# A block of mixers with grouped experts: gathered tokens packed by expert into 512 places, read at register addresses

**Profiler page.** One profiled execution on the slowest core, in us unless ns is written; L12 is line 12 of the kernel. 1 busy time (PEld: TensorE's weight loads), 2 busy tenths in 40 slices (PEclk: granted clock), 3 DMA queues, 4 the chain that ended last, 5 costly groups with the idle time before them and its releaser, 6 DMA issues.

```text
span 1627.9 us, 23954 instructions
## 1 busy us (share of the span) xinstructions
PE 1565.2 (96%) x9663; PEld 1220.4 (75%) x9663; DVE 1033.9 (64%) x1603; ACT 650.7 (40%) x927; POOL 0.2 (0%) x4
## 2 busy tenths in 40 slices
PE   6999899999999998999999999999999999999998
PEld 3788656766787875567667868977647788989998
DVE  3667744423795377544237969449857664699886
ACT  3445332322573343223225763424234442354443
POOL 0000000000000000000000000000000000000000
PEclk9999999999999999999999999999999999999999
DMA  9977798888998597987888973325713333645540
GB/s 351 307 232 244 281 347 332 321 336 326 364 339 289 183 352 280 359 335 300 343 323 363 343 256 104 109 79 202 250 60 91 104 117 125 211 154 183 182 156 27
DMA packets 188245, 393.12 MB, mean 241 GB/s; under 512 B 11365, under 2 KB 102232, under 8 KB 174824
## 3 DMA queue, kind: packets, MB, share of 16 engines
q1 hardware_dynamic: 186462, 390.21, 66.9%
q10 hardware_dynamic: 1674, 1.38, 0.3%
HBM read 390.52 MB, written 1.05 MB: 241 GB/s over the span
## 4 chain that ended last, share of the span: by engine, by line
PE 82%; DMA 7%; DVE 6%; ACT 3%; issue 1%; ACTq 0%; SPq 0%; DVEq 0%
PE bank L718 10%; PE bank L1143 8%; PE bank L1705 8%; PE bank L1170 4%; PE bank L1206 4%; PE bank L1448 4%; PE bank L745 4%; PE bank L1156 4%; PE bank L1716 4%; DMA ring<-in_moe_w_up_dram 3%; PE bank L1239 3%; PE bank L762 3%; PE bank L1224 2%; PE bank L923 2%; PE bank L864 2%; PE bank L778 2%
## 5 line engine op out<-in xcount | busy, mean ns | idle before, releaser
L2717 DVE TENSOR_TENSOR parts<-ring,parts 128x2048 fp32r<-128x2048 f32 x84 | 191.7, 2291 | 169.5 <-ACT parts L2015 169.0
L1803 ACT ACTIVATE work<-bank 128x256 f32<-128x256 f32 (+3 forms) x228 | 99.4, 448 | 366.8 <-PE bank L718 58.1
L2015 ACT ACTIVATE parts<-ring 128x2048 fp32r<-128x2048 f32 x84 | 160.4, 1920 | 154.1 <-DMA ring<-in_moe_w_up_dram 49.5
L718 PE MATMUL bank<-hh,ring 128*128 128x256 f32 x640 | 141.5, 380 | 2.3 <-ACT work L1803 1.8
L718 PEld LDWEIGHTS bank<-hh,ring 128*128 128x128 f32 x640 | 120.6, 190 | 21.4 <-issue 5.8
L1143 PE MATMUL bank<-parts 128*128 128x512 f32 x576 | 132.5, 391 | 0.0
L1705 PE MATMUL bank<-parts 128*128 128x256 f32 x1056 | 128.6, 284 | 2.2 <-DVE parts L3346 2.2
L1705 PEld LDWEIGHTS bank<-parts 128*128 128x128 f32 x1056 | 127.6, 192 | 3.0 <-issue 3.0
L1143 PEld LDWEIGHTS bank<-parts 128*128 128x128 f32 x576 | 107.7, 188 | 27.2 <-issue 4.9
L1170 PE MATMUL bank<-ring,work 128*64 128x512 f32 x512 | 113.4, 595 | 5.6 <-DMA ring<-in_moe_w_up_dram 5.6
L3301 DVE TENSOR_TENSOR parts<-ring,parts 128x2048 fp32r<-128x2048 f32 x37 | 84.8, 2292 | 14.2 <-ACT parts L2328 13.6
(11 more groups left out here) (386 smaller groups left out, 2672.9 us busy)
## 6 DMA issues: line engine op xcount, KB each, us to landing
ring<-in_moe_w_gate_dram SPq DMA_DIRECT2D x64, 1024.0 KB, 9.4
ring<-in_moe_w_up_dram SPq DMA_DIRECT2D x64, 1024.0 KB, 6.0
ring<-in_moe_w_down_dram SPq DMA_DIRECT2D x64, 1024.0 KB, 9.1
ring<-in_ada_w_dram SPq DMA_DIRECT2D x48, 1024.0 KB, 8.7
ring<-in_w_in_dram SPq DMA_DIRECT2D x32, 1024.0 KB, 5.9
ring<-in_w_mod_dram SPq DMA_DIRECT2D x24, 1024.0 KB, 7.3
ring<-in_w_up_dram SPq DMA_DIRECT2D x22, 1024.0 KB, 5.1
ring<-in_gla_w_in_dram SPq DMA_DIRECT2D x12, 1024.0 KB, 8.8
```

The costliest lines, as they stand in the source:

```text
L718: ins = pe.matmul(ps[:, 0:n], w[:, k, m * P:(m + 1) * P], rhs(k), start=k == 0, stop=k == kt - 1)
L1803: act.activation(dst, view, func, **kw).then_inc(tiles.taken, 1)
L2015: act.activation(moe_w[:, i % 3, 0, :], ring[:, g % RING, :], ACT.Identity)\
L2717: dve.tensor_tensor(moe_w[:, i % 3, 1, :], ring[:, (MOE_AT[layer] + AT[n, kind, half, 0]) % RING, :], moe_w[:, i % 3, 0, :].bitcast(F32), ...
```

**Old kernel.**

| | before |
|---|---|
| time, median of 3 (range) | 1632.86 us (1630.31 to 1633.09) |
| profiled execution, its span | 1629.92 us, 1627.9 us |
| TensorE (PE) busy | 1565.2 us, 96% |
| VectorE (DVE) busy | 1033.9 us, 64% |
| ScalarE (ACT) busy | 650.7 us, 40% |
| ring loads (queue q1) | 390.21 MB, 66.9% of 16 engines' span |
| chain that ended last | PE 82%, DMA 7%, DVE 6%, ACT 3% |

**Task.**

```python
scores = sigmoid(t @ router_w)                     # 256 x 16
# one group of 4 experts by the sum of its two best biased scores, then the two best experts in it
combine = ...                                      # 256 x 16, two entries a token, their sum is 1
out = zeros_like(t)
for e in range(N_EXPERTS):
    he = silu(t @ w_gate[e]) * (t @ w_up[e])
    out = out + combine[:, e:e + 1] * (he @ w_down[e])
```

**Modification.** All gathered tokens are packed into 512 places: expert after expert, each beginning where the one before it in rank ends, so that one gather of 512 columns serves pairs, tiles and few. Where a rank begins is known only at run time (`starts`). It is loaded into registers of ScalarE and VectorE, and slices of the gathered array `x_placed` are taken at these addresses: ScalarE copies the two slices of a pair into `x_pair` (two buffers) ahead of each pair, the tiles are split from slices as before. Lanes beyond an expert's count hold other experts' tokens; they are left out in the scatter by a place number of zero. The second gather is gone. The spread of the slot numbers is moved from behind `places` to behind the last gather, ahead of the first pair. The combine weights are now computed as 16 x 512 and brought to each unit's lanes by slices at register addresses and nine transposes (`owns_turned`) between the first pair's up matmuls and its turn. The place numbers are made once, no longer in each layer.

```diff
-FEW_AT = 3 * P - FEW
-PLACES = 8 * P
-PAIRED = 4 * P
-BASES = [-3072, -2048, -1024] + [P * r for r in range(4)] + [PAIRED + 64 * r for r in range(8)] + [FEW_AT]
+PLACES = 4 * P
...
-        x_pair = room(KT, PAIRED)
-        r_from = used[0]
-        x_tile = room(KT, 4 * P)
+        x_placed, x_pair = room(KT, PLACES + P), room(2, KT, P)
...
+                def slots_spread():
+
+                    ps = to_dve.fill(pe)
+                    for which in range(2):
+                        for t in range(TT):
+                            ins = pe.matmul(ps[:, which * T + t * P:which * T + (t + 1) * P],
+                                            r_slot[:, which, t:t + 1].to_broadcast([P, P]), ident, start=True, stop=True)
+                    close(to_dve, ins)
+
+                def gather(to, j):
 
...
                 for j in range(4, KT):
-                    gather(to_act, j, PAIRED)
-                bank_zero = max(j for j in range(KT) if act_turns[first_in + j] == 0)
+                    gather(to_act, j)
+                slots_spread()
...
                 def pair_in(n, kind):
 
+                    pe.wait_ge(sem("x_paired"), 9 * layer + 2 * UNITS[n][1] + 2)
...
-                            if n == 0 and kind == "gate":
-                                pe.wait_ge(to_act.taken, first_in + max(k, bank_zero) + 1)
                             for r in range(2):
-                                at = UNITS[n][1] * P + 64 * r
-                                ins = pe.matmul(unit_bank(n, kind, 0)[64 * r:64 * r + 64, :], x_pair[:, k, at:at + 64],
+                                ins = pe.matmul(unit_bank(n, kind, 0)[64 * r:64 * r + 64, :],
+                                                x_pair[:, UNITS[n][1] % 2, k, 64 * r:64 * r + 64],
...
                 def places():
 
                     pe.wait_ge(sem("combine"), layer + 1)
-                    pe.wait_ge(sem("picked"), 4 * layer + 4)
                     ps = to_dve.fill(pe)
-                    for tile in range(8):
-                        for t in range(TT):
-                            pe.matmul(ps[:, 32 * tile:32 * tile + 32], pick[:, t, tile * P:(tile + 1) * P],
-                                      r_own_parts[:, t].rearrange("p o e -> p (o e)"), start=t == 0, stop=t == TT - 1)
                     for t in range(TT):
-                        for h_ in range(4):
-                            ins = pe.matmul(ps[32 * h_:32 * h_ + 32, 256:256 + EXPERTS],
-                                            pick[:, t, FEW_AT:FEW_AT + FEW].bitcast(F32),
-                                            r_own[:, EXPERTS * t:EXPERTS * t + EXPERTS], start=t == 0, stop=t == TT - 1)
+                        for o in range(2):
+                            ins = pe.matmul(ps[0:EXPERTS, :], r_own_parts[:, t, o, :], pick[:, t, :],
+                                            start=(t, o) == (0, 0), stop=(t, o) == (TT - 1, 1))
                     close(to_dve, ins)
+
+                def owns_turned():
+
+                    pe.wait_ge(sem("unit_own"), layer + 1)
                     ps = to_dve.fill(pe)
-                    for which in range(2):
-                        for t in range(TT):
-                            ins = pe.matmul(ps[:, which * T + t * P:which * T + (t + 1) * P],
-                                            r_slot[:, which, t:t + 1].to_broadcast([P, P]), ident, start=True, stop=True)
+                    for u in range(9):
+                        ins = pe.transpose(ps[:, EXPERTS * u:EXPERTS * u + EXPERTS], unit_own[:, u, :],
+                                           ident[0:EXPERTS, 0:EXPERTS])
                     close(to_dve, ins)
 
                 pending = None
                         if n:
                             down(n - 1, 0)
                         else:
-                            for j in range(4):
-                                gather(to_dve, j, 0)
+                            owns_turned()
                         turn(n)
                         if n:
                             down(n - 1, 1)
-                        else:
-                            for j in range(4, KT):
-                                gather(to_dve, j, 0)
-                            marks["gathered", layer] = to_dve.n
...
-                    elif i == 2:
-                        act.wait_ge(sem("dve_tile_ready"), marks["gathered", layer])
                     act.activation(moe_w[:, i % 3, 0, :], ring[:, g % RING, :], ACT.Identity)\
                         .then_inc(sem("high_ready"), 1)
 
...
-                    act.wait_ge(sem("dve_tile_taken"), marks["gathered", layer])
-                    act.activation(x_split[:, i % 2, 0], x_tile[:, :, i * P:(i + 1) * P], ACT.Identity)\
+                    act.activation(x_split[:, i % 2, 0], x_placed[:, :, placed(3 + i, P)], ACT.Identity)\
                         .then_inc(sem("x_high"), 1)
 
+                at_register = {}
+
+                def placed(rank, n):
+
+                    if rank not in at_register:
+                        at_register[rank] = act.value_load(starts[0:1, rank:rank + 1], min_val=0, max_val=PLACES)
+                    return bass.ds(at_register[rank], n)
+
+                def x_paired(i):
+
+                    if i >= 2:
+                        act.wait_ge(*used(2 * i - 4, "up", 1))
+                    for r in range(2):
+                        act.activation(x_pair[:, i % 2, :, 64 * r:64 * r + 64], x_placed[:, :, placed(7 + 2 * i + r, 64)],
+                                       ACT.Identity).then_inc(sem("x_paired"), 1)
+
+                act.wait_ge(sem("starts_ready"), layer + 1)
+                for rank in (7, 8):
+                    placed(rank, 64)
                 for j in range(KT):
-                    take(x_pair[:, j, :], n=512)
+                    take(x_placed[:, j, 0:PLACES], n=PLACES, done=j == KT - 1 or None)
+                x_paired(0)
                 act.activation(h_nat[:, 0], hh[:, :, T:TC], ACT.Identity).then_inc(sem("h_nat_high"), 1)
+                x_paired(1)
                 act.wait_ge(sem("h_nat_low"), layer + 1)
...
+                    if n < 5:
+                        x_paired((n + 3) // 2)
+                    else:
+                        act.wait_ge(*used(4, "up", 1))
+                        act.activation(x_pair[:, 0, :, 0:FEW], x_placed[:, :, placed(15, FEW)], ACT.Identity)\
+                            .then_inc(sem("x_paired"), 1)
...
-                bases = con[:, C_BASE:C_BASE + EXPERTS].unsqueeze(2).to_broadcast(table)
-                tt(r_ofe, r_of, bases, mul)
-                v(dve.tensor_reduce(r_base, r_ofe.rearrange("p r e -> p e r"), AX, add))
+                tt(r_ofe, r_gt, r_n.unsqueeze(1).to_broadcast(table), mul)
+                v(dve.tensor_reduce(r_base, r_ofe, AX, add))
...
+                for i, of_expert in enumerate((r_base, r_n)):
+                    tt(r_ofe, r_of, of_expert.unsqueeze(1).to_broadcast(table), mul)
+                    v(dve.tensor_reduce(r_ranked[:, i, :], r_ofe, AX, add))
+                    if i == 0:
+                        v(dve.memset(x_placed[:, :, PLACES:], 0.0))
+                        v(dve.tensor_copy(starts[:, :], r_ranked[:, 0, :]), sem("starts_ready"))
+                v(dve.memset(placed_own[:, PLACES:], 0.0))
                 ps = take()
...
                 ps = take()
                 took(dve.tensor_copy(slot_rows[:, :, :], ps.rearrange("p (a t) -> p a t", a=2)))
+                ps = take()
+                took(dve.tensor_copy(placed_own[:, 0:PLACES], ps[0:EXPERTS, :]))
+                for i in range(4):
+                    v(dve.tensor_copy(unit_own[:, i, :], placed_own[:, placed(3 + i, P)]))
+                    for r in range(2):
+                        v(dve.tensor_copy(unit_own[:, 4 + i, 64 * r:64 * r + 64], placed_own[:, placed(7 + 2 * i + r, 64)]))
+                v(dve.tensor_copy(unit_own[:, 8, :].rearrange("p (h n) -> p h n", h=4),
+                                  placed_own[:, placed(15, FEW)].unsqueeze(1).to_broadcast([EXPERTS, 4, FEW])),
+                  sem("unit_own"))
                 silu(0)
+                ps = take()
+                for rows, to, at, each in ((slice(0, P), slice(0, 4), 3, 17), (slice(0, 64), slice(4, 8), 71, 18),
+                                           (slice(64, P), slice(4, 8), 72, 18)):
+                    v(dve.tensor_copy(r_scale[rows, to], ps[rows, at:at + 3 * each + 1:each]))
+                took(dve.tensor_copy(r_scale[:, 8:9], ps[:, 9 * EXPERTS - 1:9 * EXPERTS]))
                 hidden(0)
-                for j in range(KT):
-                    ps = take()
-                    took(dve.tensor_copy(x_tile[:, j, :], ps))
```

More of the change, by code:

```diff
@@ L128 @@
 SLOT = 2048
-C_ID, C_ONE, C_SGN, C_EPS, C_IOTA, C_TRI, C_RANGE, C_BACK, C_BASE, C_SLOT, C_BLK, C_ROT, C_COS, C_SIN, C_FWD, C_BWD, C_SEL, C_TALLY, C_END = np.cumsum(
-    [0, 128, 128, 1, 1, 4, 16, 16, 16, 16, 9, 128, 128, 256, 256, 128, 128, 192, 16]).tolist()
```

(78 more changed lines are left out.)

**Forecast.** The load queue was taken to set the pace at the first pair of both expert stages. Loads 0.3 us later and 1.5 us for a slower clock make 1.8 us a layer, in all 3.6 us: 1636.5 us, between 1626 and 1643.

**After the run.** Run time went up by 0.58%.

The kernel became slower: 1640.67 us, the median of 6 runs (1637.61 to 1643.0), against 1630.1 us for 6 runs of the kernel before beside it; the ratio is 1.0058, with a 95% interval of 1.0041 to 1.0075, so 6.7 to 12.2 us.

The account below looks back on a forecast made before the run.

Parts of the forecast that it names:

- the late start of the first pair: Ahead of the first pair: last eviction and two copies (0.60 us each) and register loads (1 us), together about 2.9 us.
- The sign: Whole kernel: slower, by 3.6 us in all; chances slower 0.43, within 0.2% 0.40, faster 0.17.
- the second gather's 7.9 us a layer: Behind the first pair's up matmuls: two removed blocks, about 3.97 us each, lie before a DMA wait, become idle time.
- ring loads: At the first pair: weight loads into six slots of 1 MB; their full queue sets the pace, not TensorE.
- 0.3 us later: First pair: slots free 2.9 us later, but the eight loads behind run without gaps; the last lands 0.3 us later.
- TensorE then waits about 5 us instead of 1.23 us: Ahead of the first pair's down matmuls: TensorE's wait for the last load grows from 1.23 us to about 5 us.
- The sum: Per layer: last load 0.3 us later plus 1.5 us for the slowed clock, 1.8 us; in all 3.6 us.
- 1.23 + 7.9 + 2 - 2.9 + 0.3: First pair's wait: old wait, removed gather, about 2 us of removed small matmuls, less the added wait, plus later loads.
- The clock: After TensorE's idle time: a clock of 0.58 slows the 3.65 us down half and what follows, an estimated 1.5 us.

**Why the prediction was right, and where it was not.**

**The main cause of the slowdown is a new wait for VectorE, between the up matmuls and the down matmuls of the first pair (the first two experts that run on gathered tokens).** The combine weights are brought to the units' lanes by 13 copies at register addresses, each behind a register load of its own, 0.95 us apart; TensorE's nine transposes waited 6.43 us for the last of them in layer 0 and 6.28 us in layer 1. With the 13 loads alone moved to an earlier idle time of VectorE, the kernel took 1631.55 us instead of 1640.67: 9.1 us of the 10.6 us between the medians of after and before. The second cause is the late start of the first pair: with the pair read at fixed addresses and the start addresses not waited for, the kernel took 1635.13 us, 5.5 us less. With both it took 1627.21 us, 0.19% under the kernel before beside it; the two costs are more than the whole loss, since the matmuls that were removed give a little back. By place, of the 12.6 us between the two profiled spans 8.0 us lie between the start of the gather and the first pair, and 4.0 us between there and the first full unit (an expert that computes all tokens), where the waits took more than the removed matmuls gave.

The sign was forecast, and so was the reason why the removed gather brings so little, though that reason acts only once VectorE's wait is gone. The prediction said that the second gather's 7.9 us a layer lie in front of a wait for ring loads and become idle time. With the register loads out of the way, the down matmuls did wait for the ring loads, twice in layer 0 (1.16 and 1.20 us), and the last half landed 40.2 us after the gather's start, where before it was 40.1 us: the estimate was 0.3 us later. In layer 1 it was 41.4 against 38.3 us, so 3.1 us later, ten times the estimate; there the first pair had started 4.6 us later than before, counted from the gather. And where, with the loads moved ahead, 32 matmuls of dead work a layer stood in the gather's old place, 7.8 us in layer 0 and 9.0 us in layer 1, they lengthened the way from the first pair to the first full unit by 2.0 and 2.2 us; by the medians they cost 7.1 us in all (1638.64 against 1631.55 us), under half of their own time. So more than half of the gather's time was idle time already or came back by the clock, but not all of it.

The step that failed is "TensorE then waits about 5 us instead of 1.23 us", by which the ring loads would end the idle time. In the changed kernel TensorE waited 6.43 us for VectorE ahead of the transposes, and 1.62 and 0.69 us more around the transposition of the pair's hidden values behind them, which the prediction did not count; no down matmul waited for a ring load: the DMA share was 0.00 from 238 to 242 us, with all that was asked for landed. The sum counted register loads on ScalarE, ahead of the pair, and left out the 13 on VectorE, though the diff shows them, each in front of a copy whose end is waited for. A bound on their cost could be had from the profile of before: the 1.01 us between VectorE's write of the experts' order and the first ring load that needs it in a register of SyncE bounds one register load from above, and at anything near it 13 of them in a row outlast the 7.1 us of the up matmuls. The 5 us do not come out of the prediction's terms either: 1.23 + 7.9 + 2 - 2.9 + 0.3 is 8.5 us; nothing else in the sum used them.

The late start was the right mechanism with a size too small. It was put at 2.9 us a layer (its terms, 0.60, twice 0.60 and 1.01, make 2.8); from the start of the gather to the first pair it took 13.4 us against 10.1 in layer 0 and 13.3 against 8.6 in layer 1, so 3.3 and 4.7 us. Missing was VectorE's path to the starts, the addresses where the experts' places begin: in layer 0 their write ended at 202.92 us, behind the fill of the spare places with zeros (0.91 us), and ScalarE loaded its two registers from 202.95 to 204.21 us, with the first gather's banks full since 202.62 us. The clock has a part in both sizes: the gather's first half took 5.20 us against 6.25 in layer 0, but 5.88 against 4.79 in layer 1, at a granted clock of 0.64 against 1.00; whether the change brought that about stays open. The spread of the tokens' slot numbers, eight matmuls moved ahead of the pair (1.05 us), cost nothing there, since the pair waited 1.09 us longer for ScalarE's copies.

The clock was forecast as seen: after idle time it fell. The granted clock was 0.50 from 234 to 238 us and 0.61 in the next 4 us, so TensorE was at its lower level, 1.2 GHz, for most of that time; the down matmuls took 9.16 us, and 7.09 us where dead work kept the clock at 1.00. That is 2.1 us (2.9 us in layer 1, where they took 9.97 us), where 1.5 us was the estimate for this and what follows. The Trainium skill, "TensorE: Matmul & The Clock Gate", in the part on the clock gate, says that the throttled clock is the default and that activity releases it. The trace agrees: 0.50 after the wait, 1.00 in the same place with matmuls in it.

The time fell within the range and the direction was right, but the largest term of the loss was not in the sum, and that the range held is in part luck. The forecast was 3.6 us over 1632.86 us, the median of the first three runs of the kernel before; measured were 10.6 us over 1630.1 us. Without VectorE's term the kernel stands at 1631.55 us, 1.8 us over the 1629.73 us of the runs beside it, and the 1636.5 us of the forecast would have been too high.

**What to carry to other kernels.**

A register load is work of the engine whose register it is, and a row of copies, each behind its own load and followed by a wait, runs at the pace of the loads (0.95 us apart here, 0.32 us with the loads moved ahead): load the registers early, while that engine is idle. When matmuls are taken away ahead of a wait for loads, look for what the waiting engine will wait for next, in each engine's own order, not for the matmuls' time. Long idle time on TensorE can be paid twice, since the work behind it may run at the lower clock: here the down matmuls took 9.16 instead of 7.09 us behind a stretch with 6.43, 1.62 and 0.69 us of waits, while in the kernel before the clock stayed at 1.00 through a wait of 1.23 us.

**What the runs showed of the hardware that was not expected.**

A load of a register from on-chip memory took 0.64 us on VectorE, 13 in a row in 8.35 us; on ScalarE two loads took 1.26 us in layer 0 and 1.05 us in layer 1. The profile lists three instructions for each: on VectorE, in the kernel after, TENSOR_LOAD with a median of 0.30 us, FUSED_REGOPS with 0.19 us and SEQ_ASSERT with 0.02 us, on ScalarE 0.28, 0.15 and 0.02 us; the rest is gaps. The kernel states bounds for each value it loads (`min_val`, `max_val`); no run shows whether leaving them out would shorten the load. The address in a register itself costs little: the copies took 0.18 to 0.22 us and followed one another 0.32 us apart on average once the registers were there. The Trainium skill, "Runtime: NRT & Kernel Launch", in the section "Instruction fetch mechanics", gives about 200 ns a register for loads from HBM. The loads here are from on-chip memory, and TENSOR_LOAD alone took 0.30 us on VectorE; no run here loads a register from HBM.
